# Eight raw homes for the key and value weights, later splits, and one copy of k less in a streaming encoder step

## The edit

The homes `more_raw` are used from the first key slot on. As they lie where `XL` lies now (the two tensors change places), and the memory's parts move into `XH` as `MH` and `ML`, the first four loads wait only for the last projection that reads `XL` and for the sum `XO`. The 16 key and value slots go round eight homes. The loads of all slots are still issued in the order of the slots. For the first key slots, the split stands behind the slot three before, not four before, in the schedule. Level 0 of the linear attention reads `ckT` in place, where GpSimd made a copy of it into `hK` before.

```diff
     if _q >= HL:
-        SPLIT_AFTER[_n] = max([SPLIT_BEFORE[_n]] * (SPLIT_BEFORE[_n] is not None) + [_n - (RAW if _n < FIRST_LATE else LEAD)])
+        SPLIT_AFTER[_n] = max([SPLIT_BEFORE[_n]] * (SPLIT_BEFORE[_n] is not None) + [_n - (RAW if _n < FIRST_SLOT[G_OF[("w_k", 0)]] else HL if _n < FIRST_LATE else LEAD)])
...
 MORE_RAW, LAST_RAW = 4, 4
+FIRST_MEM = FIRST_SLOT[G_OF[("w_k", 0)]]
+assert (FIRST_LATE - FIRST_MEM) % (RAW + MORE_RAW) == 0
 BUFFER, USED_BEFORE, _last_use = {}, {}, {}
 for _n in range(len(SLOTS)):
     _r = (_n - FIRST_LATE) % (RAW + MORE_RAW + LAST_RAW)
-    BUFFER[_n] = _n % RAW if _n < FIRST_LATE else (FIRST_LATE + _r) % RAW if _r < RAW else _r
+    _m = (_n - FIRST_MEM) % (RAW + MORE_RAW) if _n < FIRST_LATE else _r
+    if _n < FIRST_MEM:
+        BUFFER[_n] = _n % RAW
+    elif _m < MORE_RAW:
+        BUFFER[_n] = RAW + _m
+    else:
+        BUFFER[_n] = (FIRST_MEM + _m) % RAW if _m < RAW + MORE_RAW else _m
     USED_BEFORE[_n] = _last_use.get(BUFFER[_n])
     _last_use[BUFFER[_n]] = _n
...
+        XL = sb("XL", [P, KC, L], F32R, into=mix_ctx)
         XH = sb("XH", [P, KC, L], F32R, into=mix_ctx)
-        XL = sb("XL", [P, KC, L], F32R, into=mix_ctx)
+        MH, ML = (XH[:, 4 * i:4 * i + 4, :].rearrange("p k n -> p (k n)").rearrange("p (k n) -> p k n", k=KC) for i in range(2))
...
-        hg_pool = Steps(sem("hg_pool"), [(c, own(c, ["k0"] + [f"k{l}" for l in range(1, LEVELS + 1)]) + ["kd"] + own(c, ["qe"]))
+        hg_pool = Steps(sem("hg_pool"), [(c, own(c, [f"k{l}" for l in range(1, LEVELS + 1)]) + ["kd"] + own(c, ["qe"]))
...
                 if USED_BEFORE[n] is not None:
                     sp.wait_ge(*released(USED_BEFORE[n]))
+                elif RAW <= BUFFER[n] < RAW + MORE_RAW:
+
+                    sp.wait_ge(slot_done, LAST_SLOT[G_OF[("c_i", 1)]] + 1)
+                    sp.wait_ge(*own_pool.at(0, "own"))
                 elif BUFFER[n] >= RAW:
 
-                    sp.wait_ge(slot_done, FIRST_LATE)
-                    if BUFFER[n] >= RAW + MORE_RAW:
-
-                        sp.wait_ge(*mo_act.at(0, "st"))
+                    sp.wait_ge(*mo_act.at(0, "st"))
...
-                        mh, ml = (m[:, kk, t * P:(t + 1) * P] for m in (XH, XL))
+                        mh, ml = (m[:, kk, t * P:(t + 1) * P] for m in (MH, ML))
...
-                    pe.wait_ge(*hg_pool.at(c, f"k{l}"))
+                    if l:
+                        pe.wait_ge(*hg_pool.at(c, f"k{l}"))
...
-                        q = mm(hg_bank(l).rearrange("p (a b i) -> p a b i", a=2, b=2)[:, i, :, :], hK[:, i, :], hQ[:, i, :, :])
+                        q = mm(hg_bank(l).rearrange("p (a b i) -> p a b i", a=2, b=2)[:, i, :, :], hK[:, i, :] if l else ckT[:, i, tile], hQ[:, i, :, :])
...
-                f(XH[:, two, 0:N_MEM], memT[:, two, :], ACT.Copy).then_inc(*mems_act.did(x, "hi"))
+                f(MH[:, two, :], memT[:, two, :], ACT.Copy).then_inc(*mems_act.did(x, "hi"))
...
-                pool.tensor_tensor(XL[:, two, 0:N_MEM], memT[:, two, :], XH[:, two, 0:N_MEM].bitcast(F32), ALU.subtract)\
+                pool.tensor_tensor(ML[:, two, :], memT[:, two, :], MH[:, two, :].bitcast(F32), ALU.subtract)\
                     .then_inc(*mems_pool.did(x, "lo"))
...
-                if ph == "v" and c == OWN:
-                    pool.wait_ge(*hg_pe.at(c - 1, "S"))
-                    pool.tensor_scalar(hK[:], ckT[:, :, tile], 1.0, 1.0, ALU.mult, ALU.mult).then_inc(*D_("k0"))
-                elif ph[0] == "b":
+                if ph[0] == "b":
```

## The program it belongs to

```python
def hgrn2_recurrence(q, k, v, log_f, s0):          # linear attention, in chunks
    ...
        bc = jnp.cumsum(lf_c, axis=2)
        decay = jnp.exp(jnp.where(incl[..., None], bc[:, :, :, None, :] - bc[:, :, None, :, :], -jnp.inf))
        att = jnp.einsum('bhid,bhjd,bhijd->bhij', q_c, k_c, decay)
        ...
def mixing_block(h, ...):
    proj = h @ w_in
    ...
    out = jnp.concatenate([o_a, y_b, o_c], axis=-1) @ w_out
def memory_kv(mem, norm_mem, w_k, w_v):
    mn = rmsnorm(mem, norm_mem)
    k = (mn @ w_k).reshape(bsz, -1, MEM_HEADS, MEM_HEAD_DIM)
    v = (mn @ w_v).reshape(bsz, -1, MEM_HEADS, MEM_HEAD_DIM)
...
def layer(...):
    x = x + mix
    x = x + memory_cross_attention(rmsnorm(x, norm_attn[l]), mem_k, mem_v, w_q[l], w_o[l])
    f, f_conv_new = conv_ffn(rmsnorm(x, norm_ffn[l]), ...)
    return x + f, ...
```

## Where the time went without the edit

| | us |
|---|---|
| time, median of 3 | 457.17 (457.16 to 457.89) |
| the profiled execution's own time | 455.91 |
| span of the profile | 453.7 (cores: 445.4 to 454.0) |
| TensorE busy | 407.0 (90%) |
| VectorE, ScalarE, GpSimd busy | 246.5, 226.8, 216.1 |
| weights and other data moved | 81.62 MB, mean 180 GB/s |

### Profiler output for the unedited kernel

The page is one execution under the profiler, slowest core; times in us unless marked ns, Lnnn a source line. Parts: engine busy times, 40 slices in busy tenths (PEclk is TensorE's granted clock), DMA queues, the critical chain, the costliest instruction groups (busy, mean ns, idle before and its releaser), DMA issues.

```text
span 453.7 us, 7667 instructions; the slowest of 8 cores (445.4 to 454.0 us)
## 1 busy us (share of the span) xinstructions
PE 407.0 (90%) x2915; PEld 269.7 (59%) x2915; DVE 246.5 (54%) x541; ACT 226.8 (50%) x403; POOL 216.1 (48%) x187
## 2 busy tenths in 40 slices
PE   2999999998878899967999999999999999998893
PEld 2777777887655766435887783446455454545451
DVE  0487699758762457341857122113345645657873
ACT  4646677896524443647243350422465354244861
POOL 1266687943311111073469841000767686568641
PEclk9999999999965999989899999999999999998998
DMA  7984522140010113837135848999997988989700
GB/s 208 300 287 167 212 77 84 48 138 2 3 51 3 51 46 96 267 109 226 46 99 152 261 122 278 288 320 334 324 319 258 325 272 261 310 296 287 242 0 27
DMA packets 23771, 81.62 MB, mean 180 GB/s; under 512 B 3118, under 2 KB 4006, under 8 KB 23608
## 3 DMA queue, kind: packets, MB, share of 16 engines
q1 hardware_dynamic: 22722, 78.38, 54.2%
q0 software_dynamic: 800, 2.74, 1.8%
q10 hardware_dynamic: 214, 0.03, 0.0%
HBM read 78.34 MB, written 2.80 MB: 179 GB/s over the span
## 4 chain that ended last, share of the span: by engine, by line
PE 65%; DVE 15%; ACT 8%; issue 6%; DMA 3%; POOL 1%; ACTq 0%; DVEq 0%; POOLq 0%
PE pg L820 51%; PE pm L820 11%; DVE t_uv L1358 2%; DVE t_WL L1267 2%; DMA t_raw<-in_weights_dram 2%; ACT t_WH L1776 2%; DVE t_more_WL L1267 2%; DVE t_uv L1351 1%; DVE t_ug L1351 1%; DMA t_kvT<-in_x_dram 1%; ACT t_tmp L1776 1%; ACT L1776 1%; ACT t_more_WH L1776 1%; DVE t_ug L1353 1%; PE pm L1084 1%
## 5 line engine op out<-in xcount | busy, mean ns | idle before, releaser
L2186 POOL TENSOR_TENSOR t_WL<-t_raw,t_WH 128x512 fp32r<-128x512 f32 (+1 forms) x56 | 98.8, 1781 | 113.5 <-ACT t_WH L1776 113.2
L1776 ACT ACTIVATE t_WH<-t_raw 128x512 fp32r<-128x512 f32 (+2 forms) x59 | 46.2, 808 | 26.7 <-PE pg L820 17.8
L820 PE MATMUL pg<-t_XH,t_WH 128*128 128x512 f32 (+1 forms) x120 | 49.5, 413 | 1.0 <-DVE t_XL L1260 0.8
L820 PE MATMUL pg<-t_XL,t_WH 128*128 128x512 f32 (+1 forms) x120 | 46.8, 390 | 0.0
L820 PE MATMUL pg<-t_XH,t_WL 128*128 128x512 f32 x112 | 43.8, 391 | 0.0
L1776 ACT ACT_TABLE_LOAD x27 | 34.6, 1283 | 1.7 <-PEq L2442 1.3
L820 PE MATMUL pg<-t_raw,t_XO 128*80 128x512 f32 (+1 forms) x64 | 30.6, 609 | 0.0
L820 PE MATMUL pg<-t_WH,t_XH 128*128 128x512 f32 x64 | 27.8, 434 | 2.8 <-DVE t_Kn L1283 1.4
L820 PEld LDWEIGHTS pg<-t_XH,t_WH 128*128 128x128 f32 (+1 forms) x120 | 21.8, 182 | 9.1 <-DVE t_XL L1260 2.9
L820 PE MATMUL pg<-t_WL,t_XH 128*128 128x512 f32 x64 | 25.4, 397 | 0.0
L820 PE MATMUL pg<-t_WH,t_XL 128*128 128x512 f32 x64 | 25.4, 396 | 0.0
(11 more groups left out here) (370 smaller groups left out, 955.5 us busy)
## 6 DMA issues: line engine op xcount, KB each, us to landing
t_raw<-in_weights_dram SPq DMA_DIRECT2D x76, 512.0 KB, 5.3
t_more_raw<-in_weights_dram SPq DMA_DIRECT2D x30, 512.0 KB, 6.9
t_last_raw<-in_weights_dram SPq DMA_DIRECT2D x28, 512.0 KB, 7.3
t_kvT<-in_x_dram SPq DMA_DIRECT2D x4, 512.0 KB, 7.6
t_tmp<-in_mem_prompt_dram SPq DMA_DIRECT2D x1, 1024.0 KB, 12.3
t_memT<-in_mem_cols_dram SPq DMA_DIRECT2D x1, 1024.0 KB, 14.7
t_Kn<-in_cache_mem_k_dram SPq DMA_DIRECT2D x1, 1024.0 KB, 7.0
t_Vn<-in_cache_mem_v_dram SPq DMA_DIRECT2D x1, 1024.0 KB, 7.3
```

The lines of the kernel that those rows point to most:

```text
L820: return pe.matmul(out, lhsT, rhs, start=start, stop=stop)
L1776: return act.activation(out, in_, fn, **kw)
L2186: q = pool.tensor_tensor(low_of(n)[:, m], buffer(n)[:, m], high_of(n)[:, m].bitcast(F32), ALU.subtract)
```

## Forecast, written ahead of the run

TensorE was taken to set the pace from 184 to 227 us, stopping for others. Stops of 6.9 us plus half of 2.8 us of clock gave at most 8.3; three quarters, 6 us, gave 451.0 us (446.8 to 455.5).

## On the chip

The kernel now needs 1.1% less time.

The time fell from 457.53 us (median of 4, 457.16 to 458.49) to 452.44 us (median of 4, 451.94 to 453.81): ratio 0.989, 95% interval 0.986 to 0.992. That is 5.1 us, 1.1%. In some executions of any of these kernels the cores of one die are granted a lower clock and the time is some per cent longer; the ratios and medians given here leave those executions out. The profiled execution of the changed kernel was the longest of its four (453.81 us), and its slowest core is core 7, where it was core 4 before. The cores reach the own tile of the linear attention between 181 and 189 us in both kernels; those that lost less granted clock until then come first (before, cores 2 and 7 at 182 and 183 us with 0.98 of full speed until then, the other six after 186 us with 0.95). So stretches are compared from one event to the next, over all cores, and not by the end of one core.

The account below looks back on a forecast made before the run.

Parts of the forecast that it names:

- 6.9 us of TensorE's stops: Between 184 and 227 us, TensorE's stops of 3.98 and 2.91 us were claimed to nearly go, 6.9 us together.
- 1.4 us of granted clock: Lowered clock (0.93 and 0.88 over 16 and 14 us) cost 2.8 us; perhaps half was claimed to come back.
- three quarters of that: Share of the at most 8.3 us counted, 6 us, since first key load starts about one slot earlier, splits no further ahead.
- the early output weights: In what follows, output weights leaving once value slots are split should carry the gain; TensorE busy 11.90 of 12 us there.
- TensorE's stop of 3.98 us before level 1: TensorE waits for the next level's k, behind GpSimd's low split of the first key slot; 3.98 us claimed to nearly go.
- The homes bring the first key weights earlier: Slots asked one to four earlier, into own homes; ScalarE's 2.70 us wait for first key weights claimed to nearly go.
- The stop of 2.91 us before the gated delta rule's transposes: After ScalarE's 2.58 us wait at 206 us for another slot, TensorE stands 2.91 us; both claimed to nearly go.

## Review

### Why the forecast came out close, and where its sum was wrong

The forecast was 451.0 us (range 446.8 to 455.5) for a measured 452.4. Its sum had 6.9 us of TensorE's stops and 1.4 us of granted clock, and counted three quarters of that, 6 us. The direction and the size held, but not the parts: of the waiting in the key and value stage only 0.9 us went in the mean of the cores, the clock gave back 1.7, and the early output weights, at which the sum put nothing, gave about 2 us.

**The main cause of the gain** is twofold, and each half was measured. First, the order on GpSimd. Each weight slot is split, the high part written by ScalarE and the low part by GpSimd; with the later split, the k of the linear attention's level 1 comes ahead of the first key slot's low part, and TensorE no longer stands about 4 us for it. With this line alone the kernel took 0.9935 of the time before (0.9911 to 0.9960, about 3.0 us). Second, the output weights are asked for as soon as the value slots are split: with that request alone put back to its old place, the changed kernel rose from 0.9904 to 0.9951 of the time before, 2.1 us. The two sum to the change's own 5.1 us, closer than intervals of a microsecond and more to either side can promise. From the other side, everything but the later split took 0.9942 (0.9918 to 0.9966), about 2.6 us.

1. *TensorE's stop of 3.98 us before level 1 goes.* Right. From level 0 of the linear attention to level 1 it took 7.1 to 8.3 us on the eight cores before and 3.4 to 3.5 us after. The Trainium skill, in "PSUM — Partial Sum Buffer", section "Engine vs sequencer instructions", says that the queues of ScalarE, VectorE and GpSimd are strictly first in, first out. The trace agrees: level 1's k waited behind two low pieces of 2.48 us in all before. In the changed kernel the second level's k, whose input ScalarE had ready at 197.97 us, started at 204.27 us behind six pieces of 7.56 us in all.

2. *The homes bring the first key weights earlier, and so ScalarE's waits for loads go.* Wrong for the first key slot. On the slowest cores ScalarE waited 2.70 us for it before and 3.93 us after (2.2 to 3.4 and 2.5 to 4.5 us over the eight cores); with the homes but the old split order it waited 2.4 to 4.5 us, and level 1 was again 7.3 to 9.2 us behind level 0. What the forecast itself noted, that loads go out in slot order and that of the first key slot only behind the last output-gate slot, held: the first stop went by the order of the split, not by the load.

3. *The stop of 2.91 us before the gated delta rule's transposes goes with ScalarE's wait for a load.* Wrong: it became 3.61 us (in the mean of the cores 2.6 before, 3.5 after). The wait for the load did go, but three slots are now split in a row, so the second level's k stands behind six low pieces, VectorE behind it and ScalarE behind VectorE (4.45 us). From ScalarE's next table load to TensorE's transposes it is 7.81 us on the slowest core of either kernel, and TensorE now arrives earlier. With the third slot split later still, four pieces stood ahead, and the stop fell to 1.68 us; but 1.43 us came back at a later level, and the time, 0.9881 (0.9854 to 0.9909), can't be told from that of the change.

4. *About a quarter of the sum is lost.* Of the stops, far more was lost. Level 1 came 4.2 us sooner behind level 0, but over the key and value stage (from the last transposes of v to the last value evacuation) TensorE's waiting fell only from 9.9 to 9.0 us in the mean. The rest came back before the first key evacuation: TensorE waited 1.9 to 3.7 us for output-gate rows that stand behind the first split on ScalarE, where it had waited 0.47, and 0.9 us longer at the transposes.

5. *Half of 2.8 us of granted clock comes back.* Right, and a little more: the same 350 matmuls of the stage took 74.9 us of TensorE's time in the mean before and 73.2 after, 1.7 us less. From 180 to 235 us the granted clock was 0.94 on six cores and 0.91 on two before, 0.97 on six and 0.94 on two after. It goes with the first stop: behind that stop eight matmuls took 2.2 to 3.6 us on the eight cores before, and 1.89 us on seven of eight without it. With the later split alone the matmuls took 73.1 us, with the homes but the old order 74.4. The two slowest cores, which the forecast's windows and their counterparts come from, do not show it: both had 0.94.

6. *The early output weights only carry the gain.* Under-sized: this was the second half of it. The forecast read one core's window, 11.90 of 12 us busy, and took the stage for safe. Before, TensorE stopped at the output and query projections on four of eight cores, 0.6 to 1.5 us in all, and those cores took 15.66 to 16.81 us from the first output to the first query matmul, where the others took 14.93. In the changed kernel all eight take 14.93 or 14.94. In the mean of the cores that is a small thing (180.2 to 179.5 us from the last value evacuation to the end), but the time is that of the slowest core, and the stops fall on late cores.

That the sum came so close is in part luck: what the stops of the key and value stage did not give, the early output weights did.

The copy of k that level 0 no longer needs was on no path. Before, GpSimd made it at 176.09 us in 0.58 us and level 0 began at 189.28 us; level 0 came at least 1.9 us after the transposes of v with the copy and without. It was not tried alone. The kernel with the split alone (0.9935) and that with split, homes and late output weights (0.9951) may or may not differ; the intervals overlap, so nothing shows that the homes gain or cost anything within the key and value stage.

### What to carry to other kernels

When an engine stands for an operand, look at what its producer does just ahead of it in program order: moving a long piece of work behind a short one that others wait for took away a stop that earlier loads had not. Where one engine's stop is taken away, follow the chain one step further before the next stop is counted as gained; here ScalarE's wait for a load became a wait for GpSimd. And read a stage on all cores: a stop on the late ones alone sets the time, and what a change does to the granted clock can be hidden on the one pair of cores that the pages show.

### What was not expected of the hardware

The stops at the output projection pick their cores. In the kernel before, in the one with the later split alone and in the one with the output weights asked late, exactly one core of each pair (0 and 1, 2 and 3, 4 and 5, 6 and 7) stopped. In eleven of these twelve pairs it was the one that reached its output projection later, counted from its own first instruction; in the twelfth both were within 0.04 us. In the first 3 us from its first output matmul, the core that stopped got 18 to 243 GB/s and its neighbour 265 to 325. So in these runs the core that was behind its neighbour fell further behind. The Trainium skill, in "HBM Reference", section "Specifications (TRN2)", says that the two cores of a domain share its bandwidth, and that each gets about its share when both stream. The pattern agrees, but no run here loaded one core of a pair with the other idle, and no trace here shows that the cores of a pair start together, so the cause is argued and not shown. A core that is slow to get weights for some other reason would be late and stop as well.

On the core with the longest stop (2.28 us) the granted clock was 0.90 in the window of the stop, and the group of four matmuls behind it took 3.01 us where the same group took 1.91 us before: the stop cost more than its own length. From the last value evacuation to the end that core took 185.4 us, and the four cores without a stop 179.3 to 179.7; its stops were 2.85 us, and how much of the rest is the clock's was not taken apart.
